# Sums for the block down products of an MLP: ten of 18 on VectorE, eight on GpSimd at other points, with another order of weight slots

**Profile.** The page is one execution under the profiler, slowest core; times in us unless marked ns, Lnnn a source line. Parts: engine busy times, 40 slices in busy tenths (PEclk is TensorE's granted clock), DMA queues, the critical chain, the costliest instruction groups (busy, mean ns, idle before and its releaser), DMA issues.

```text
span 2227.3 us, 39942 instructions
## 1 busy us (share of the span) xinstructions
PE 2129.7 (96%) x15422; PEld 2051.1 (92%) x15422; DVE 1681.4 (75%) x2284; ACT 887.2 (40%) x1302; POOL 405.7 (18%) x291
## 2 busy tenths in 40 slices
PE   8999999999999999999999999998999999999998
PEld 7998788999898998999998998998999999999997
DVE  8877675798778678686768776668786786877866
ACT  5323541553333333333345555434333333333342
POOL 0000000013414224134000000004142241341301
PEclk9999999999999999999999999999999999999999
DMA  4334224501111110111111111101111101111112
GB/s 178 113 101 132 92 70 136 196 29 49 38 57 38 57 44 31 66 47 38 57 46 60 43 43 50 44 29 39 58 47 47 57 30 62 40 38 57 47 48 78
DMA packets 59139, 140.79 MB, mean 63 GB/s; under 512 B 6417, under 2 KB 30641, under 8 KB 59057
## 3 DMA queue, kind: packets, MB, share of 16 engines
q1 hardware_dynamic: 52720, 121.84, 16.4%
q0 software_dynamic: 3888, 14.16, 1.9%
q10 hardware_dynamic: 2448, 3.64, 0.5%
HBM read 120.62 MB, written 18.99 MB: 63 GB/s over the span
## 4 chain that ended last, share of the span: by engine, by line
PE 73%; DVE 13%; issue 5%; DMA 3%; POOL 3%; ACT 2%; DVEq 0%; SPq 0%; POOLq 0%; ACTq 0%
PE acc L760 25%; PE acc L1169 17%; PE acc L1224 14%; PE ms L1169 8%; PE ms L1224 4%; DVE X L2141 3%; DVE WL L2141 2%; PE ms L760 2%; DMA WD<-in_w_mlp 2%; POOL cst L706 2%; DVE HL L2141 2%; DVE TT L2141 2%; ACT WH L1401 1%; PE acc L1009 1%; DVE XL L2144 1%
## 5 line engine op out<-in xcount | busy, mean ns | idle before, releaser
L1224 PE MATMUL acc<-HH,WH 128*128 128x264 f32 x1176 | 348.2, 296 | 59.8 <-DVE HB L2144 33.8
L760 PE MATMUL acc<-XH,WH 128*128 128x352 f32 x1072 | 354.4, 331 | 13.0 <-DVE WL L2141 2.8
L760 PE MATMUL acc<-XL,WH 128*128 128x352 f32 x1072 | 344.7, 322 | 0.0
L1224 PE MATMUL acc<-HL,WH 128*128 128x264 f32 x1176 | 339.9, 289 | 0.0
L1224 PE MATMUL acc<-HH,WL 128*128 128x264 f32 x1176 | 339.3, 288 | 0.0
L760 PE MATMUL acc<-XH,WL 128*128 128x352 f32 x1048 | 337.7, 322 | 0.0
L2141 DVE TENSOR_TENSOR X<-X,acc 128x528 f32<-128x528 f32 (+2 forms) x358 | 259.8, 745 | 55.8 <-PE acc L760 55.6
L1224 PEld LDWEIGHTS acc<-HH,WH 128*128 128x128 f32 x1176 | 226.8, 193 | 74.8 <-DVE X L2141 37.5
L709 POOL TENSOR_TENSOR TT<-TT 128x528 f32<-128x528 f32 x56 | 79.7, 1425 | 1139.5 <-ACT TT L1920 1091.7
L2141 DVE TENSOR_TENSOR WL<-WR,WH 128x512 fp32r<-128x512 f32 (+1 forms) x195 | 178.1, 914 | 87.1 <-ACT WH L1401 62.8
L1224 PEld LDWEIGHTS acc<-HL,WH 128*128 128x128 f32 x1176 | 226.8, 193 | 0.0
(11 more groups left out here) (466 smaller groups left out, 5528.9 us busy)
## 6 DMA issues: line engine op xcount, KB each, us to landing
WR<-in_w_mlp SPq DMA_DIRECT2D x64, 512.0 KB, 3.2
WD<-in_w_mlp SPq DMA_DIRECT2D x64, 512.0 KB, 3.3
WR<-in_w_stream POOLq DMA_DIRECT2D x27, 512.0 KB, 4.5
WR<-in_w_stream SPq DMA_DIRECT2D x24, 512.0 KB, 3.2
X<-in_x_t SPq DMA_DIRECT2D x8, 528.0 KB, 9.6
LA<-in_x_t SPq DMA_DIRECT2D x24, 176.0 KB, 2.5
xz_scratch<-LA SPq DMA_DIRECT2D x24, 176.0 KB, 1.8
X<-xz_scratch SPq DMA_DIRECT2D x8, 528.0 KB, 7.1
```

Of the source, the lines that this page charges most:

```text
L760: return pe.matmul(out, lhs, rhs, start=start, stop=stop)
L1224: last = pe.matmul(B_PAIR[q][:, h, :], ring(w, at)[:, q * P:(q + 1) * P], x[:, h, :], start=p in (D_S1, D_A11, D_A12) and k == 0 and j == ...
```

**Starting point.**

| what | us |
|---|---|
| median of 3 runs | 2241.1 (2237.0 to 2244.44) |
| the profiled execution's own time | 2229.13 |
| its span | 2227.3 |
| TensorE matmul (PE) busy | 2129.7 (96%) |
| VectorE (DVE) busy | 1681.4 (75%) |
| ScalarE (ACT) busy | 887.2 (40%) |
| GpSimd (POOL) busy | 405.7 (18%) |
| idle of TensorE ahead of the `pair` matmuls (L1224, three rows of the waits) | 33.8 + 26.0 + 4.7 |
| one turn, from one first sum on GpSimd to the next (754.84 to 844.34) | 89.5 |
| low part of 128x512 on VectorE with GpSimd idle (start 797.06) | 0.69 |
| low part of 128x528 on VectorE with GpSimd idle (start 798.27) | 0.70 |

**Reference program.**

```python
def channel_mixer(x, g_norm, w_up, w_down):
    h = jnp.square(jax.nn.relu(rmsnorm(x, g_norm) @ w_up))
    return h @ w_down
...
        yp = yp + channel_mixer(yp, norm_mlp[layer], w_up[layer], w_down[layer])
        ys = ys + channel_mixer(ys, norm_mlp[layer], w_up[layer], w_down[layer])
```

**Patch.** Ten of the 18 sums go to VectorE, into its program order in the up product of group 1 (`first_sums`, `next_sums` and two differences of hidden blocks); the eight that stay on GpSimd each wait for the mark at which VectorE begins the additions of a product (`adding`). In the down product VectorE now forms the low parts of two steps and then does the four additions in a row, where they were interleaved before. The three slots of the ring are used in another order, so that the unit A22 of group 1 waits for mark 4 of its up product in place of mark 5, and the low part of A22 comes ahead of the addition `c22`.

```diff
-RING_AT = (0, 3584, 3072)
+RING_AT = (3584, 0, 3072)
 F0, F1 = 1, 0
 A11, S1, S2, S4, S3, A12, A22 = range(7)
 D_S1, D_S4, D_A11, D_S2, D_S3, D_A22, D_A12 = range(7)
 D_BLOCK = ((1, 1), (0, 1), (0, 0), (0, 1), (1, 1), (1, 0), (0, 0))
-UP_AT = ((1, 0, 2, 1, 0, 2, 1), (0, 1, 2, 0, 1, 2, 1))
-PAIR_AT, REST_AT, END_AT = (0, 2, 1), (0, 2, 1, 0), (3, 4, 5, 6)
+UP_AT = ((0, 1, 2, 0, 1, 2, 1), (0, 1, 2, 0, 1, 2, 0))
+PAIR_AT, REST_AT, END_AT = (1, 2, 0), (1, 2, 0, 1), (3, 4, 5, 6)
...
-W_SUMS, H_SUMS = 10, 8
+W_SUMS, H_SUMS = 8, 6
...
-                def w_sum(out, a, b, op):
-                    return pool.tensor_tensor(out, a, b, op).then_inc(pair_w_sum, 1)
-
                 def h_sum(out, a, b, op):
                     return pool.tensor_tensor(out, a, b, op).then_inc(pair_h_sum, 1)
 
                 def turn(i):
-                    raws, u, w, h = i * 32 + 32, i * TURN_UNITS + 2 * UP_UNITS, i * W_SUMS, i * H_SUMS
+                    m, u, h = i * TURN_MARKS + 2 * UP_MARKS, i * TURN_UNITS + 2 * UP_UNITS, i * H_SUMS + H_SUMS * TURNS * layer
                     sq, ready = i * 4 + FT * layer, i * PAIR_UNITS + H_COUNT * layer
-                    for k in range(2):
-                        pool.wait_ge(h_sq, sq + k + 1)
-                        h_sum(HID[0][k][1], HID[0][k][1], HID[0][k][0], ALU.subtract)
-                    for k in range(2):
-                        pool.wait_ge(raw_in[k][F0], 16 * HG * layer + raws)
-                        pool.wait_ge(raw_in[k][F1], 16 * HG * layer + raws)
-                        w_sum(W_SUM[k], D_A21_AT[k], D_A22_AT[k], ALU.add)
-                        w_sum(D_A21_AT[k], D_A11_AT[k], D_A21_AT[k], ALU.subtract)
-                    for k in range(2):
-                        pool.wait_ge(u_ready[layer], u + 2 * D_S1 + k + 1)
-                        pool.wait_ge(pair_w_sum, W_SUMS * TURNS * layer + w + 2 * k + 2)
-                        w_sum(W_SUM[k], D_A22_AT[k], D_A21_AT[k], ALU.subtract)
-                        pool.wait_ge(pair_w_sum, W_SUMS * TURNS * layer + w + 2 * k + 5)
-                        w_sum(W_SUM[k], D_A12_AT[k], W_SUM[k], ALU.subtract)
+
+                    def adding(p):
+                        pool.wait_ge(mark[layer], m + (5 * p + 2))
+
+                    adding(D_S1)
                     for k in range(2):
                         pool.wait_ge(h_ready, ready + 2 * D_S1 + k + 1)
                         pool.wait_ge(h_sq, sq + k + 3)
                         h_sum(HID[0][k][1], HID[1][k][1], HID[0][k][1], ALU.subtract)
+                    adding(D_S4)
                     for k in range(2):
                         pool.wait_ge(u_ready[layer], u + 2 * D_S4 + k + 1)
-                        w_sum(W_SUM[k], D_A22_AT[k], D_A21_AT[k], ALU.subtract)
+                        pool.tensor_tensor(W_SUM[k], D_A22_AT[k], D_A21_AT[k], ALU.subtract).then_inc(pair_s2_again, 1)
+                    adding(D_A11)
                     for k in range(2):
                         pool.wait_ge(h_ready, ready + 2 * D_A11 + k + 1)
-                        pool.wait_ge(pair_h_sum, H_SUMS * TURNS * layer + h + k + 3)
+                        pool.wait_ge(pair_h_sum, h + k + 1)
                         h_sum(HID[0][k][0], HID[0][k][1], HID[0][k][0], ALU.subtract)
+                    adding(D_S2)
                     for k in range(2):
                         pool.wait_ge(h_ready, ready + 2 * D_S2 + k + 1)
-                        pool.wait_ge(pair_h_sum, H_SUMS * TURNS * layer + h + k + 5)
+                        pool.wait_ge(pair_h_sum, h + k + 3)
                         h_sum(HID[0][k][1], HID[1][k][0], HID[0][k][1], ALU.subtract)
 
...
-                    up_hi(layer, 1, A22, m + 5, raws + 16, None)
+                    up_hi(layer, 1, A22, m + 4, raws + 16, None)
...
+                    ws = i * W_SUMS + W_SUMS * TURNS * layer
+
+                    def w_sum(out, a, b, op):
+                        tt(out, a, b, op).then_inc(pair_w_sum, 1)
+
+                    def first_sums(k):
+                        for f in (F0, F1):
+                            dve.wait_ge(raw_in[k][f], 16 * HG * layer + raws + 32)
+                        w_sum(W_SUM[k], D_A21_AT[k], D_A22_AT[k], ALU.add)
+                        w_sum(D_A21_AT[k], D_A11_AT[k], D_A21_AT[k], ALU.subtract)
+
+                    def next_sums(k):
+                        dve.wait_ge(u_ready[layer], u + (UP_UNITS + k + 1))
+                        dve.wait_ge(pair_w_sum, ws + (4 * k + 2))
+                        w_sum(W_SUM[k], D_A22_AT[k], D_A21_AT[k], ALU.subtract)
+                        dve.wait_ge(pair_w_sum, ws + (4 * k + 3))
+                        w_sum(W_SUM[k], D_A12_AT[k], W_SUM[k], ALU.subtract)
+
                     second_relu(0, m - UP_MARKS)
                     up_lo(layer, 1, S1, u + 2)
                     up_lo(layer, 1, S2, u + 3)
                     up_sum(layer, 1, S4, sums, None, u + 2)
                     up_lo(layer, 1, S4, u + 4)
+                    for k in range(2):
+                        dve.wait_ge(h_sq, FT * layer + i * 4 + (k + 1))
+                        tt(HID[0][k][1], HID[0][k][1], HID[0][k][0], ALU.subtract).then_inc(pair_t1, 1)
                     up_lo(layer, 1, S3, u + 5)
+                    first_sums(0)
                     up_lo(layer, 1, A12, u + 6)
                     c12(1, m, n)
+                    up_lo(layer, 1, A22, u + 7)
                     c22(1, m)
-                    up_lo(layer, 1, A22, u + 7)
                     w_lo(0)
                     x_lo(0)
+                    next_sums(0)
                     c11(1, m)
                     first_relu(1, e)
+                    first_sums(1)
                     w_lo(1)
                     x_lo(1)
                     second_relu(1, m)
                     w_lo(2)
                     x_lo(2)
-                    for p in range(7):
-                        if p:
-                            add(p - 1, 3)
-                        if p == 6:
-                            up_sum(layer, 0, S1, sums + 4, raws + 48)
-                            up_lo(layer, 0, A11, u + 22)
-                            add(6, 0)
-                            up_sum(layer, 0, S3, sums + 4)
-                            add(6, 1)
-                            up_sum(layer, 0, S2, sums + 4)
-                            add(6, 2)
-                            up_lo(layer, 0, S1, u + 23)
-                            add(6, 3)
-                        else:
-                            if p:
-                                w_lo(2 * p + 2)
-                                x_lo(2 * p + 2)
-                            add(p, 0)
-                            w_lo(2 * p + 3)
-                            add(p, 1)
-                            x_lo(2 * p + 3)
-                            add(p, 2)
+                    next_sums(1)
+                    add(0, 0)
+                    add(0, 1)
+                    add(0, 2)
+                    add(0, 3)
+                    for p in range(1, 6):
+                        for d in (2 * p + 1, 2 * p + 2):
+                            w_lo(d)
+                            x_lo(d)
+                        for q in range(4):
+                            add(p, q)
+                    w_lo(13)
+                    x_lo(13)
+                    up_sum(layer, 0, S1, sums + 4, raws + 48)
+                    up_lo(layer, 0, A11, u + 22)
+                    add(6, 0)
+                    add(6, 1)
+                    up_lo(layer, 0, S1, u + 23)
+                    add(6, 2)
+                    add(6, 3)
+                    up_sum(layer, 0, S3, sums + 4)
+                    up_sum(layer, 0, S2, sums + 4)
...
+                    c22(0, m + (UP_MARKS + PAIR_MARKS))
                     up_lo(layer, 0, A22, u + 28)
-                    c22(0, m + (UP_MARKS + PAIR_MARKS))
```

More of the change, by code:

```diff
@@ L339, in trunk_kernel @@
         raw_in = [[sem(f"raw_in{g}{slot}") for slot in range(RAW)] for g in range(2)]
-        pair_w_sum, pair_h_sum = sem("pair_w_sum"), sem("pair_h_sum")
+        pair_w_sum, pair_s2_again = sem("pair_w_sum"), sem("pair_s2_again")
+        pair_t1, pair_h_sum = sem("pair_t1"), sem("pair_h_sum")
         u_hi, u_ready = sem("u_hi"), [sem("u_ready0"), sem("u_ready1")]
@@ L1413, in up_hi, with pair_hi @@
                 unit_hi(layer, UP_AT[g][j], up_source(g, j))
-            def pair_hi(layer, d, free, raws, sums):
+            def pair_hi(layer, d, free, raws, sums, again):
                 p, k = d // 2, d % 2
@@ L1423, in pair_hi, with pair_h_hi @@
                 else:
-                    act.wait_ge(pair_w_sum, W_SUMS * TURNS * layer + sums + ({D_S1: 1, D_S3: 2}[p] + 2 * k if p in (D_S1, D_S3)
-                                                           else 6 + 2 * k if p == D_S4 else 9 + k))
+                    if p == D_S2:
+                        act.wait_ge(pair_s2_again, 2 * TURNS * layer + again + (k + 1))
+                    else:
```

(25 more changed lines are left out.)

**Effect.** Faster: a run takes 3.6% less time than it did.

The changed kernel took 2158.57 us (median of 4 runs, 2153.98 to 2161.95) against 2239.05 us for the kernel before in the same comparison: a ratio of 0.9637, with a 95% interval of 0.9607 to 0.9667. That is 80 us less, where 39 had been forecast and 2178 was the lower end of the range. The profiled execution has a span of 2152.2 us, 75.1 less than that of before.

A forecast was written before the change was run, and what follows sets the result against it. TensorE was taken to bound the kernel, idling around the down product; 22 us inside it plus 21 at its start less 4 for first additions gave 39 of 2241, so 2202 us, range 2178 to 2230.

The forecast's parts named there:

- additions in a row beside GpSimd would let the four low parts fit ahead of the next mark: Inside the down product, low parts fitting ahead of the first mark would win back 22 of the 30.7 us.
- the moved sums would not hold the rectifier longer: At the down product's start, the rectifier would come about 0.9 us late in place of 2.4: 21 us back.
- the first additions would queue behind the last sums: At the down product's start, this queueing on VectorE would cost about 4 us of the gain.
- The rival that put the sums on VectorE in front of the rectifier: Sums hold the rectifier 3 us longer a turn (42 us), against 22 won: about 2260 us; slower by over 0.3%: 0.08.
- the first one: TensorE's waits around the down product, 60 us plus 4.7 for the first bank, were all the change could win.
- the weights of the up product's last unit, A22, landing 2.9 us sooner: In the up product, A22 one mark sooner brings the weights GpSimd's sum waited for about 2.9 us sooner.
- the moved sums counted as neutral: VectorE's ten sums of 0.69 (7 us a turn) are offset by its other up-phase work shrinking as much without GpSimd.

**Why the prediction was right in its direction and wrong in its size.**

**The main cause.** A turn went from 89.0 to 84.1 us because TensorE waits less in the down product for instructions that queue on VectorE. In a turn at full clock its weight loads waited 4.2 us for additions and 2.5 for the rectifier before, and 1.1 and 0.8 after. The waits for additions fell through the order of the additions together with the moments at which GpSimd works. With only the additions interleaved with low parts again they were 5.3 us, and the kernel took 2228.39 us against 2230.68 before: 64 of the 69 us that 14 turns had won were lost (4.6 us a turn). With only the marks for GpSimd's eight sums taken out they were 2.0 us and the kernel took 2181.65 us (1.4 us a turn). The wait for the rectifier fell through the ten sums on VectorE and the ring: with only these sums moved back to GpSimd it was 1.9 us and the kernel took 2182.61 us (1.5 us a turn), with only the old ring 1.4 us and 2170.7 us (0.5 us a turn). The row of additions put alone into the kernel before gave 2217.15 us against 2232.84, 1.4 us a turn of the 4.9, and left the rectifier's 2.5 us. The four losses sum to 8.0 us where 4.9 were won, so they are no terms of a sum. The row is the part without which the rest was worth least: 0.3 us a turn with the marks, and without them 0.2, or 2.0 in the one such turn of full length that kept the full clock.

**How they depend on each other.** A low part of 0.7 us on VectorE takes up to 1.85 us beside a GpSimd sum, while an addition from PSUM stays at 0.7. In the interleaved order two low parts stand between the first and the third addition, and the bank that TensorE wants next hangs on the third: in the kernel with only this order restored, low parts of 1.35 and 1.18 us made TensorE wait 0.93 us, and again 0.98 in the next product. In a row, the four additions come right behind their marks, in 2.9 us, and a stretched low part eats VectorE's idle time first. With GpSimd at the marks, its sums (2.65 us at one mark) fall on the additions, which they do not slow; only the first of them still stretch a sum on VectorE to 1.69 us. So the marks help the row and not the interleaved order, where the same sums fall on the low parts: TensorE's weight loads waited 5.3 us a turn for additions there with the marks, and 4.0 at full clock without. The Trainium skill, page "SBUF — State Buffer", section "SBUF: two separate sides", says that a VectorE operation with two SBUF inputs and a GpSimd operation that reads SBUF take an exclusive lock on a shared port pair, so that the later one is blocked. The rows agree: low parts (two SBUF inputs) grew by up to 1.15 us beside GpSimd sums of 1.3 to 1.8 us, and additions (one input in PSUM) did not grow.

**What was forecast rightly.** That additions in a row beside GpSimd would let the four low parts fit ahead of the next mark, that the moved sums would not hold the rectifier longer, and that the first additions would queue behind the last sums. In the list of TensorE's waits the rectifier's went from 33.8 to 8.3 us, 25.5 less where 21 were forecast, and those for additions from 30.7 to 11.7, 19.0 less where 22 - 4 = 18 were. Together that is 64.5 to 20.0 us, 44.5 less, near the 39 of the forecast. The rival that put the sums on VectorE in front of the rectifier and so lost time did not come.

**The step that failed** is the first one: that the listed waits of TensorE's matmuls, 60 us and 4.7, were all that could be won. They understate what a turn lost. Two turns of the kernel before, each in a stretch of 89 us (us, then busy us and count of TensorE's matmuls, its weight loads, VectorE, ScalarE and GpSimd, then the granted clock):

```profile
666.00:755.00 89.00, 83.59 (x674) 82.27 (x673) 68.75 (x90) 31.72 (x54) 27.19 (x19) 1.00 0.14 47
755.00:844.00 89.00, 84.08 (x670) 83.23 (x670) 67.29 (x91) 31.23 (x53) 27.05 (x18) 0.98 0.14 47
```

In the first the weight loads were idle for 6.7 us, and the matmul waits listed in it sum to 5.4: a matmul's wait begins at a modelled end, behind that of the weight loads. In the second the clock fell, and in single microseconds:

```profile
776.00:777.00 1.00, 0.00 (x0) 0.00 (x0) 1.00 (x1) 0.00 (x0) 0.92 (x2) 1.00 0.00 0
...
782.00:783.00 1.00, 0.00 (x0) 0.00 (x0) 1.00 (x3) 1.00 (x3) 1.00 (x1) 1.00 0.00 0
...
787.00:788.00 1.00, 1.00 (x8) 1.00 (x7) 1.00 (x2) 0.00 (x0) 1.00 (x1) 0.63 0.00 0
788.00:789.00 1.00, 1.00 (x7) 1.00 (x6) 1.00 (x2) 0.02 (x1) 0.22 (x1) 0.50 0.00 0
789.00:790.00 1.00, 1.00 (x6) 1.00 (x6) 0.39 (x1) 1.00 (x2) 0.45 (x1) 0.50 0.00 0
790.00:791.00 1.00, 1.00 (x8) 1.00 (x7) 0.70 (x2) 0.15 (x1) 0.87 (x1) 0.67 0.00 0
```

TensorE idled at 776 and 782, and from about 787.3 to 790.7 it worked at a granted 0.50, the lower of its two levels, 1.2 GHz. Its matmuls there count as busy and not as waiting, yet the turns are hardly longer for it: the three turns of this kernel that kept the full clock took 89.0 us each, this one 89.5, and the other full-length turns with such a stretch 88.9 to 89.2. Where the clock did not fall, TensorE waited that time out for VectorE instead. The sum of waits over 14 turns, 11 of them with such a stretch, was therefore 4.6 us a turn where 6.7 were lost. The changed turn has idle weight loads of 1.9 us and the full clock in all 14 turns, and 6.7 - 1.9 = 4.8 us is the 4.9 by which it is shorter. So the term that was mis-sized is the time to be won: 6.7 us a turn, 94 in 14 turns, in place of 64.5, and the turns gave back 69 us of it in place of 39. Of the 30 us between these, 24.5 stood in no listed wait (69 less the 44.5 by which the list shrank), and 5.5 are what the listed waits gave beyond the forecast. The Trainium skill, page "Perfetto Trace Analysis", in the note ahead of its first section, advises to judge how near a kernel is to its roofline by MFU (the share of the matmul peak reached) and by the busy share of the weight loads, and not by the matmuls' busy time. The 6.7 us against 5.4 in one turn agree with it.

**A reason that was wrong beside it.** The sooner rectifier was put down to the weights of the up product's last unit, A22, landing 2.9 us sooner, with the moved sums counted as neutral. With the old ring, and so without that, the changed kernel lost 0.5 us a turn, and TensorE's wait for the rectifier was 1.4 us a turn in place of 0.8. The rectifier was early mainly because VectorE makes the sums itself and without GpSimd beside it: with these sums on GpSimd that wait was 1.9 us, and low parts of 1.78 and 1.79 us stood right in front of the rectifier. The 4 us taken off for the first additions were not lost either: the list has 7.0 us more for that wait, but at full clock it is 1.1 us a turn where it had been 1.4.

**What is left open.** The medians differ by 80.5 us, the profiles by 75.1 and the turns by 69. Runs of the kernel before had medians of 2230.7 to 2239 us on different chips, and the stretch ahead of the turns differed by up to 17 us between profiles of kernels that do the same there, so the rest is not put down to the change. The changed kernel was not run again beside the kernels with one part undone, so the parts are compared by the turns of one trace each. The marks alone, and the row with only the marks or only the ring beside it, were not tried.

**What to carry to other kernels.**

Where an engine is nearly full, look for what stands between the mark of a finished block and the instruction that frees its bank: put the freeing instructions in one row behind the marks and the preparation for later steps behind them. Give a second engine that contends for SBUF the moments when the first one reads PSUM without a break, and judge such parts together, since one of them alone can show little. And take what TensorE loses in a loop from the length of a turn less the busy time of its weight loads, in a turn where the clock did not fall, and not from the list of its matmuls' waits.

**What the runs showed of the hardware that was not expected.**

A drop of TensorE's clock cost almost nothing where TensorE was waiting for VectorE anyhow: in the kernel before, full-length turns with a stretch at 0.50 took 88.9 to 89.2 us (one 89.5) and those without 89.0, and with the row of additions alone put into it, full-length turns of either kind took 87.55 to 87.72 us. It did cost in the changed kernel with the additions interleaved and GpSimd not held to the marks: its one full-length turn at full clock took 87.0 us, and those with a granted mean of 0.96 about 88.8.

Waits in small pieces did not bring the clock down in one profiled run: with the interleaved order restored and GpSimd held to the marks, TensorE's weight loads waited 6.1 us a turn in pieces of about 1 us or less, and the granted clock was 1.00 in all 14 turns. The nine other runs of that kernel had granted means of 0.989 to 0.994 and were slower than the profiled one; where their clock fell is not shown.
